# Router products between the parts of the out projection, an earlier signal behind the down products, and three of eight sums of squares on VectorE

**Profiler page.** The page is one execution under the profiler, slowest core; times in us unless marked ns, Lnnn a source line. Parts: engine busy times, 40 slices in busy tenths (PEclk is TensorE's granted clock), DMA queues, the critical chain, the costliest instruction groups (busy, mean ns, idle before and its releaser), DMA issues.

```text
span 961.6 us, 16200 instructions
## 1 busy us (share of the span) xinstructions
PE 915.7 (95%) x4984; PEld 762.4 (79%) x4985; DVE 663.6 (69%) x1145; ACT 457.4 (48%) x721; POOL 294.6 (31%) x307
## 2 busy tenths in 40 slices
PE   8899999999999899999989999999999999999886
PEld 7688788888888778888887777787887787788674
DVE  6683457575665887767788887775575776687756
ACT  7433425253443533222135776564545665575653
POOL 1300000000000010001016888354354665594524
PEclk9999999999999999999978999999999999999998
DMA  8531103021202752112648999987678796989775
GB/s 301 148 87 44 44 22 110 23 69 42 67 22 92 214 199 88 66 66 98 231 179 302 354 377 368 327 262 221 221 237 250 257 359 243 326 275 339 221 249 235
DMA packets 86199, 183.56 MB, mean 191 GB/s; under 512 B 8395, under 2 KB 29216, under 8 KB 86146
## 3 DMA queue, kind: packets, MB, share of 16 engines
q1 hardware_dynamic: 76114, 153.48, 45.6%
q0 software_dynamic: 9872, 29.32, 11.5%
q10 hardware_dynamic: 160, 0.07, 0.0%
HBM read 150.89 MB, written 31.40 MB: 190 GB/s over the span
## 4 chain that ended last, share of the span: by engine, by line
PE 83%; DVE 7%; ACT 4%; issue 3%; POOL 1%; DMA 1%; DVEq 0%; ACTq 0%; POOLq 0%; SPq 0%
PE PS L1885 20%; PE PS L1887 20%; PE PS L1886 19%; PE PS L2203 2%; PE PS L2178 2%; PE PS L2205 2%; PE PS L2153 2%; PE PS L2230 1%; PE PS L2231 1%; PE PS L2237 1%; DVE WP L590 1%; ACT junk L951 1%; PE PS L2018 1%; PE PS L2138 1%; PE PS L1992 1%
## 5 line engine op out<-in xcount | busy, mean ns | idle before, releaser
L1641 DVE TENSOR_TENSOR WL<-RAW,WH 128x2048 fp32r<-128x2048 f32 x94 | 214.0, 2290 | 48.4 <-ACT WH L1064 45.5
L1064 ACT ACTIVATE WH<-RAW 128x2048 fp32r<-128x2048 f32 x96 | 183.8, 1914 | 28.2 <-PE PS L1887 18.4
L1885 PE MATMUL PS<-WH,XH 128*128 128x512 f32 x304 | 124.5, 409 | 8.0 <-DVE YB L1816 6.0
L1887 PE MATMUL PS<-WH,XL 128*128 128x512 f32 x304 | 119.8, 394 | 0.0
L1886 PE MATMUL PS<-WL,XH 128*128 128x512 f32 x304 | 119.4, 393 | 0.0
L804 POOL TENSOR_TENSOR dst<-dst,stat 128x4 f32<-128x4 f32 x8 | 8.1, 1018 | 328.1 <-DVE dst L1602 328.1
L812 POOL TENSOR_TENSOR stat<-stat 128x1 f32<-128x1 f32 x107 | 73.1, 695 | 69.4 <-ACT YB L1174 51.1
L1885 PE MATMUL PS<-HNH,WP 128*128 128x512 f32 x208 | 84.2, 405 | 1.6 <-issue 1.6
L1887 PE MATMUL PS<-HNH,WP 128*128 128x512 f32 x208 | 81.9, 394 | 0.0
L1886 PE MATMUL PS<-HNL,WP 128*128 128x512 f32 x208 | 81.7, 393 | 0.0
L1885 PEld LDWEIGHTS PS<-WH,XH 128*128 128x128 f32 x304 | 57.4, 189 | 21.4 <-issue 11.0
(11 more groups left out here) (386 smaller groups left out, 2071.3 us busy)
## 6 DMA issues: line engine op xcount, KB each, us to landing
RAW<-in_w_gate_dram SPq DMA_DIRECT2D x32, 1024.0 KB
RAW<-in_w_up_dram SPq DMA_DIRECT2D x32, 1024.0 KB
RAW<-in_w_down_dram SPq DMA_DIRECT2D x32, 1024.0 KB
wraw<-in_w_in_dram SPq DMA_DIRECT2D x22, 512.0 KB, 4.3
XT<-in_x_dram SPq DMA_DIRECT2D x8, 512.0 KB, 7.0
vo_dram<-vo SPq DMA_DIRECT2D x16, 256.0 KB, 2.1
wout<-in_w_out_dram SPq DMA_DIRECT2D x4, 1024.0 KB, 8.0
VM<-vo_dram SPq DMA_DIRECT2D x16, 256.0 KB, 5.9
```

The lines of the kernel that those rows point to most:

```text
L1064: A(WH[:, d % SPLITS, :], RAW[:, j, :], ACT.Copy).then_inc(s_whi, 1)
L1641: V.tensor_tensor(WLS[d % SPLITS][:, :], RAW[:, TURN[d][1] if d else 0, :], WH[:, d % SPLITS, :].bitcast(fp32), ALU.subtract).then_inc(s_w ...
L1885: mm(bank, ah, bh, start=start, stop=False)
L1887: return mm(bank, al, bh, start=False, stop=stop)
```

**Timings so far.**

- median of 3 runs: 963.27 us (963.26 to 966.44)
- the profiled execution: its own time: 963.42 us
- its span in the trace: 961.6 us
- mean granted TensorE clock: 0.978 of full speed
- TensorE matmuls busy: 915.7 us (95%)
- VectorE busy: 663.6 us (69%)
- ScalarE busy: 457.4 us (48%)
- GpSimd busy: 294.6 us (31%)
- chain that ended last: PE 83%, DVE 7%, ACT 4%, issue 3%, POOL 1%, DMA 1%

**Computes.**

```python
hn = rmsnorm(x, norm_mix[l])
z = hn @ w_in[l] + b_in[l]
...
hm = mlstm_chunkwise(mq, mk, mv, mi, mf)          # 4 heads of 128, chunks of 64
...
ha = swa_sink_attention(aq, ak, av, bias_band, sinks[l])
x = x + jnp.concatenate([hm, ha], axis=-1) @ w_out[l]
x = x + hier_moe(rmsnorm(x, norm_ffn[l]), w_grp[l], b_grp[l], w_er[l], b_er[l],
                 w_gate[l], w_up[l], w_down[l])
return rmsnorm(x, norm_final)

def hier_moe(x, w_grp, b_grp, w_er, b_er, w_gate, w_up, w_down):
    grp_logits = xt @ w_grp + b_grp               # top 1 of 4 groups
    e_logits = (xt @ w_er + b_er)                 # top 2 of the 4 experts of that group
    ...
    for e in range(N_EXPERTS):
        y = (jax.nn.silu(xt @ w_gate[e]) * (xt @ w_up[e])) @ w_down[e]
        out = out + combine[:, e:e + 1] * y
```

**Patch.** Five of the eight sums of squares stay on ScalarE, three go to VectorE. In the tile loop the router's products stand between the attention part and the mLSTM part of `project`, and VectorE's logits move to just ahead of `top2`. 14 filler matmuls before the ranks and 3 of 9 after them are left out. The signal `s_dn1`, on which ScalarE empties banks 1 and 3, is given at the end of the second half's down products instead of after the first half's first bank. The last unit's number in `tab` is no longer doubled, so its second half can be small; its own code gets that path. There the gathered rows are added after the first down products (`down(4, ...)`) and not ahead of them. The code of GpSimd at the end, with its `drain`, is as it was.

```diff
+SQ_ACT = 5
+        junk_dve = at("junk_dve", aq_at + 8 * KB, [P, D])
+        s_ssq_dve, SSQ_DVE = s_set, 3
...
-            pool.wait_ge(s_ssq, NT)
+            pool.wait_ge(s_ssq, SQ_ACT)
+            pool.wait_ge(s_ssq_dve, SSQ_DVE + NT - SQ_ACT)
...
-            for i in range(NT):
+            for i in range(SQ_ACT):
                 act.wait_ge(s_xin[i], 16)
                 if i >= 1:
                     act.wait_ge(s_ssq, i)
...
             group_lo(dve, 0)
+            for i in range(SQ_ACT, NT):
+                dve.wait_ge(s_xin[i], 16)
+                if i > SQ_ACT:
+                    dve.wait_ge(s_ssq_dve, SSQ_DVE + i - SQ_ACT)
+                V.scalar_tensor_tensor(junk_dve[:, :], XT[:, i, :], 1.0, XT[:, i, :], ALU.mult, ALU.mult,
+                                       accum_out=stat[:, i:i + 1]).then_inc(s_ssq_dve, 1)
...
-                if s >= 3:
-                    dve.wait_ge(s_rl, s - 2)
-                    dve.wait_ge(s_rs2, s - 2)
-                    V.scalar_tensor_tensor(lg[:, s - 3, :], PS[:, logits_bank(s - 3), 0:20], stat[:, 13 + s:14 + s],
-                                           rbias[:, :], ALU.mult, ALU.add).then_inc(s_lg, 1)
...
                 if s >= 3:
+                    dve.wait_ge(s_rl, s - 2)
+                    dve.wait_ge(s_rs2, s - 2)
+                    V.scalar_tensor_tensor(lg[:, s - 3, :], PS[:, logits_bank(s - 3), 0:20], stat[:, 13 + s:14 + s],
+                                           rbias[:, :], ALU.mult, ALU.add).then_inc(s_lg, 1)
                     top2(s - 3)
...
-            link(V.tensor_scalar(idle_[:, :], C("u"), counts[:, 3 * NU:], -1.0, ALU.subtract, ALU.is_ge))
-            link(V.scalar_tensor_tensor(tab[:, NU:2 * NU], idle_[:, :], 1.0, counts[:, NU:2 * NU], ALU.add, ALU.mult))
+            V.tensor_copy(tab[:, NU:2 * NU], counts[:, NU:2 * NU])
...
-            def project(c, half):
+            def project(c, half, between=None):
                 if c >= 1:
                     project_attention(c, half)
+                if between is not None:
+                    logits(between)
...
+            def logits(c):
+                pe.wait_ge(s_conv, 9)
+                pe.wait_ge(s_rte, 2 * c + 2)
+                for k in range(KD):
+                    last = mm(PS[:, logits_bank(c), 0:20], row_columns(c)[:, k, :], wr[:, k, :],
+                              start=(k == 0), stop=(k == KD - 1))
+                last.then_inc(s_rl, 1)
...
-                if s >= 3:
-                    c = s - 3
-                    pe.wait_ge(s_conv, 9)
...
+                if s > NT:
+                    logits(s - 3)
                 if s == NT + 2:
                     tables(range(2 * EARLY))
                 if 1 <= s <= NT:
-                    project(s - 1, 0)
-
-            for _ in range(14):
-                mm(PS[:, 5, 0:P], ones[:, :], ident, start=True, stop=True)
+                    project(s - 1, 0, s - 3 if s >= 3 else None)
+
...
-            def second_down(j, slot, full):
+            def second_down(j, slot, full, done=0):
                 with pe.If(full > 1):
                     down(j, slot, 1, 0)
-                    down(j, slot, 1, 1)
+                    last = down(j, slot, 1, 1)
+                    if done:
+                        last.then_inc(s_dn1, done)
...
-                            mm(down_bank(1, half), both_parts, WLS[slot][:, w], start=False, stop=(f == 3))
+                            last = mm(down_bank(1, half), both_parts, WLS[slot][:, w], start=False, stop=(f == 3))
+                    if done:
+                        last.then_inc(s_dn1, done)
...
                 with pe.If(second > 0):
-                    second_down(5, 0, second)
-                down(5, 0, 0, 0).then_inc(s_dn1, 1)
+                    second_down(5, 0, second, 1)
+                with pe.If(second < 1):
+                    nc.tensor.sem_inc(s_dn1, 1)
+                down(5, 0, 0, 0)
                 down(5, 0, 0, 1).then_inc(s_wused, 1)
 
-            keep_busy(9)
+            keep_busy(6)
...
                 pe.wait_ge(s_wlo, 6 * u + j + 1)
-                with pe.If(second > 0):
-                    gate_up(par, j, slot, 1)
+                second_gate_up(par, j, slot, second)
                 gate_up(par, j, slot, 0).then_inc(s_wused, 1)
...
             last_hidden(u, 0, 1)
             last_hidden(u, 1, 0)
+            pe.wait_ge(s_wlo, 6 * u + 5)
+            pe.wait_ge(s_hlo, 2 * u + 1)
+            with pe.If(second > 0):
+                down(4, 2, 1, 0)
+                down(4, 2, 1, 1)
+            pe.wait_ge(s_ye, 2 * u + 2)
+            pe.wait_ge(s_hlo, 2 * u + 2)
+            down(4, 2, 0, 0)
+            down(4, 2, 0, 1).then_inc(s_wused, 1)
             pe.wait_ge(s_gath[0], 16 * n_loop + 64 - FEWER[0])
             with pe.If(second > 0):
                 add_rows(1)
             with pe.If(second < 1):
                 add_rows(1, alone=True)
-            pe.wait_ge(s_ye, 2 * u + 2)
             add_rows(0)
-            pe.wait_ge(s_wlo, 6 * u + 5)
...
```

More of the change, by code:

```diff
@@ L1205, in _, with both_tanh @@
             u = n_loop + 1
-            act.wait_ge(s_wused, 6 * u + 3 + SPLITS)
-            for hf in (1, 0):
-                A(SG[:, hf, :], PS[:, 2 * hf, :], ACT.Tanh, scale=0.5).then_inc(s_th, 1)
+            def both_tanh():
+                act.wait_ge(s_wused, 6 * u + 3 + SPLITS)
+                for hf in (1, 0):
+                    gate_tanh(hf).then_inc(s_th, 1)
+            second = has_second(u)
+            with act.If(second > 1):
+                both_tanh()
+            with act.If(second < 1):
+                both_tanh()
+            with act.If(second > 0):
+                with act.If(second < 2):
+                    act.wait_ge(s_wused, 6 * u + 3 + SPLITS)
+                    low_rows(2).then_inc(s_glo, 1)
+                    gate_tanh(0).then_inc(s_th, 1)
+                    act.wait_ge(s_gsum, 2 * u + GSUM + 1)
+                    A(SG[0:FEW, 1, :], HB[0:FEW, 1, :], ACT.Tanh, scale=0.5).then_inc(s_th, 1)
+                    act.wait_ge(s_wused, 6 * u + 4 + SPLITS)
+                    low_rows(3).then_inc(s_glo, 1)
             def square(c, tile):
@@ L1838, in _, with both_silu @@
             u = n_loop + 1
[L1839 to L1842, removed]
-            last_lo_piece(u, 5)
[L1844 to L1849, removed]
+            def both_silu():
+                for n, hf in enumerate((1, 0)):
+                    dve.wait_ge(s_th, 2 * u + n + 1)
+                    silu(hf).then_inc(s_sil, 1)
@@ new lines, in both_times_up @@
+            def both_times_up():
+                dve.wait_ge(s_sil, 2 * u + 2)
+                dve.wait_ge(s_gate, 32 * u + 32)
+                dve.wait_ge(s_wused, 6 * u + 4 + SPLITS)
+                for hf, bank in ((1, 3), (0, 1)):
+                    times_up(hf, bank).then_inc(s_hb, 1)
+            second = has_second(u)
+            with dve.If(second > 1):
+                both_silu()
+            with dve.If(second < 1):
+                both_silu()
+            with dve.If(second > 0):
+                with dve.If(second < 2):
+                    dve.wait_ge(s_glo, 2 * u + GLO + 1)
+                    both_rows(HB[0:FEW, 1, :], 2).then_inc(s_gsum, 1)
+                    dve.wait_ge(s_th, 2 * u + 1)
+                    silu(0).then_inc(s_sil, 1)
+                    dve.wait_ge(s_th, 2 * u + 2)
+                    dve.wait_ge(s_gsum, 2 * u + GSUM + 1)
+                    V.scalar_tensor_tensor(HB[0:FEW, 1, :], SG[0:FEW, 1, :], 1.0, HB[0:FEW, 1, :],
+                                           ALU.add, ALU.mult).then_inc(s_sil, 1)
@@ new lines, in _ @@
+            last_lo_piece(u, 5)
+            with dve.If(second > 1):
+                both_times_up()
+            with dve.If(second < 1):
+                both_times_up()
+            with dve.If(second > 0):
+                with dve.If(second < 2):
+                    dve.wait_ge(s_sil, 2 * u + 2)
+                    dve.wait_ge(s_glo, 2 * u + GLO + 2)
+                    both_rows(SG[0:FEW, 1, :], 3).then_inc(s_gsum, 1)
+                    dve.wait_ge(s_gate, 32 * u + 32)
+                    dve.wait_ge(s_gsum, 2 * u + GSUM + 2)
+                    V.scalar_tensor_tensor(HB[0:FEW, 1, :], HB[0:FEW, 1, :], gt[0:FEW, 1:2], SG[0:FEW, 1, :],
+                                           ALU.mult, ALU.mult).then_inc(s_hb, 1)
+                    times_up(0, 1).then_inc(s_hb, 1)
@@ L2329, in add_rows @@
                 for half in range(2):
-                    mm(down_bank(hf, half), ident, rows_[:, hf, 512 * half:512 * half + 512], start=True, stop=alone)
+                    mm(down_bank(hf, half), ident, rows_[:, hf, 512 * half:512 * half + 512],
+                       start=alone, stop=alone)
             last_hidden(u, 0, 1)
             last_hidden(u, 1, 0)
+            pe.wait_ge(s_wlo, 6 * u + 5)
[7 more added lines that the diff above has]
+            down(4, 2, 0, 1).then_inc(s_wused, 1)
```

**Effect.** Run time went down by 1.3%.

| | before | changed |
|---|---|---|
| median, same chip | 964.62 us (963.26 to 966.44, 4 runs) | 951.38 us (949.67 to 954.25, 4 runs) |
| ratio | | 0.9865, 95% interval 0.983 to 0.9899 |
| span of the profiled execution | 961.6 us | 947.9 us (its own time 950.19 us) |
| mean granted TensorE clock | 0.978 | 0.980 |
| TensorE matmuls busy | 915.7 us | 902.6 us |

What follows compares the result with a forecast made beforehand. TensorE was taken to bound the kernel almost everywhere the change acts, so only its idle time counted. Terms 2.9 + 7.5 + 1 + 0.6 = 12.0 us off 963.3 were given as 951.5 us, range 947.5 to 957.0.

Steps and rivals of the forecast that it cites:

- Units: Expert units: the signal comes 1.4 us earlier, so six TensorE waits for VectorE's sum, 9.5 us in all, nearly vanish; 7.5 us counted.
- The doubt that ScalarE or VectorE might be busy: Expert units: ScalarE or VectorE may be busy once or twice, so 7.5 us were counted of the 9.5 us of waits.
- Start: First stage: three squares on VectorE take 3.7 us out of ScalarE's chain; TensorE's idle 2.9 us for the diagonal can be had.
- Router's products between the projection's parts: Tile loop: moving the router's products is the same work, and TensorE has no wait there to win; no gain counted.
- Fillers: Behind the loop: VectorE waited up to 1.5 us for the ranks behind 14 fillers; 1 us counted, some paid back in clock.
- the strongest way to end slower: Routing tables: without 17 fillers TensorE at half clock some 20 us, earlier signal finds VectorE busy; about 966 us; slower 0.03.
- Last unit: Last expert unit: a small second half loses four products before and twelve of its own, but final norms set the end; 0.6 us.
- The drain: Final norms: variance ready about 938.9, GpSimd's power at 940.84 behind the gathers' drain; work saved beside it buys nothing.

**Why the prediction was right, and where a step of it was wrong.**

The main cause is the earlier signal behind the down products. The products of an expert unit's second half end in banks that the next unit writes again; ScalarE and VectorE empty them when a signal says so, and that signal came six products of the first half too late. In the kernel before, TensorE waited six times, 9.5 us in all, for VectorE's sum out of these banks. With the signal alone added to the kernel before, it took 954.47 instead of 964.44 us (ratio 0.9893, 0.9863 to 0.9923), and the stretch of the expert units, from the first to the last down product of a small second half, 265.7 instead of 273.7 us. It is 265.4 to 265.7 us in every kernel with the early signal, 273.6 and 273.7 in the two without.

**Units, 7.5 us forecast: right, measured 8.2.** The reason given was that the signal comes six products of 0.23 us earlier, 1.4 us, and six waits of about 1.6 us nearly vanish. In the traces such a product comes every 0.227 us, so that six signals that each come six products earlier are worth 8.2 us, and that is what came. The doubt that ScalarE or VectorE might be busy was needless: before each of these sums VectorE had sat idle, 27.6 us in all, and with the signal 19.4.

**Start, 2.9 us forecast: the wait was right, a second part was left out.** TensorE idled 2.9 us for the diagonal while ScalarE squared eight tiles in a chain. With three squares on VectorE that wait is gone; alone, this took 0.9969 of the time (0.9939 to 0.9999), 3 us less. The sum left out that the four products behind the idle time had taken 1.06 us each and now take 0.59 us. That is the granted clock: of its two levels, 1.2 and 2.4 GHz, the products behind the idle time had run mostly at the lower (0.71 of full speed granted from 33 to 38 us). With the squares alone the way from the product before the diagonal to the second one behind it shrank by 4.6 us, 2.9 us of wait and 1.7 us of slower products. The stretch up to the tile loop shrank by 4.2 us; that mark moves by up to 2 us between kernels with the same start.

**Router's products between the projection's parts, nothing forecast: the net came out near nothing, but the reason was wrong.** The prediction called this the same work with no wait to win. TensorE has no wait there, but its clock was not steady: in the kernel before, the granted clock was 0.91 in three of four stretches of 20 us while the matmuls were busy for all of each, and with the products moved it was 1.00 in all four. The loop takes 120.9 us in each of four profiles with the new order, and 123.9 to 128.7 us in four with the old. The Trainium skill, TensorE: Matmul & The Clock Gate, section "HAM oscillation — how this bites in real kernels", lays the lower clock to idle time of TensorE between groups of matmuls. Here it fell where the profile shows no idle time, behind eight products of only 20 columns each; as the ends of matmuls are modelled in the profile, short idle times among these products are not ruled out, and the trace neither bears the page out nor contradicts it. What the lower clock costs can be read: an estimate from the granted clock in stretches of 10 us gives 5.1 us for the kernel before, whose loop is 4.7 us longer. What the loop won came mostly back before the tables, where TensorE was no longer what the others wait for: in the changed kernel the chain leaves TensorE at 441.7 us and runs in large part over steps of VectorE, GpSimd and ScalarE, while with the order put back it stays almost wholly on TensorE up to 480.4 us; and in the changed kernel TensorE waited 2.4 us for attention rows and 3.2 us for the counts ahead of the ranks. With the order put back in the changed kernel the loop was 3.0 us longer, the stretch up to the tables 6.0 us shorter than the changed kernel's 52.9, and the time 952.74 against 951.38 us, which these runs do not tell apart.

**Fillers, 1 us forecast: not contradicted, and not resolved.** With the 17 fillers back the changed kernel took 952.4 instead of 951.38 us, inside the changed kernel's spread of 949.67 to 954.25 us, and the tables' product came 1.3 us later, where kernels with the same code up to there differ by up to 2.0 us. The fall of the clock to about half, which the prediction named as the strongest way to end slower, did come (0.63 and 0.51 of full speed from 480 to 500 us without the fillers), but it did not make the kernel slower. That the fillers would pay back in clock was not seen: they held it at 0.81 instead of 0.51 between 490 and 500 us, and nothing was gained by it, most likely since VectorE's chain of small operations sets the pace there: in the changed kernel it is busy 8.31 and 9.09 us of the two 10 us from 480 to 500.

**Last unit, 0.6 us forecast: this step failed; the small half won nothing.** The prediction counted the 16 products of 0.23 us that a small second half leaves out, and let them buy little because the final norms set the end. It did not look at what a small half adds: a copy of the low rows and their sum. In ScalarE's queue the copy stood ahead of the next piece of down weights and waited 2.56 us for TensorE; VectorE's part of that piece, 2.29 us, then stood ahead of the sum. TensorE waited 6.5 us instead of 0.8, and its transposes behind that ran at 0.42 instead of 0.27 us. The end then hung on the last unit's down products and no longer on the final norms, so that premise failed too. With the half full again the stretch behind the last small down product of the units ahead took 73.6 us, against 75.0 to 75.6 us in three kernels with the small half; the times, 950.82 and 951.38 us, are not told apart. With the piece put ahead of the copy it took 73.1 us, with a wait of 3.2 us, and the kernel 948.14 us. The prediction gave no term to the other change of this unit, the gathered rows added behind the first down products: TensorE waited 1.7 us for them before and not at all after. That move was not run by itself, so its share stays open. The Trainium skill, TensorE: Matmul & The Clock Gate, section "Architectural detail: the array is 16× 32×32, not 1× 128×128", calls the queues of ScalarE and VectorE strictly first in, first out; the 2.56 us that ScalarE's piece stood behind a waiting copy, and VectorE's sum behind its part of the piece, agree with it.

**The drain.** That work saved beside GpSimd's drain buys nothing was right as a bound: the first power of the final norm came 12.86 us behind the gathers before the change, and 12.98 and 13.00 us in the two kernels whose last unit is quick again. In the changed kernel it did not bind: VectorE was later, at 14.34 us.

**The sum.** 12.0 us were forecast (963.3 less 12.0 is 951.3 us, and not the 951.5 us that the prediction gives), 13.2 came by the medians and 13.7 by the spans: 8.2 for the units, 4.2 for the start, 1.9 for the loop, the ranks and the tables together, less 0.6 in the rest. So the total is near the forecast by the two terms that were reasoned from a wait; that it is not further off is in part luck, as the clock behind the diagonal and in the tile loop was left out, and the last unit's small half won nothing.

**What to carry to other kernels.**

Where an engine waits for a chain (signal, copy, sum, bank free), count the work that the releasing engine does between the last write to the bank and the signal: moving a signal ahead of unrelated products is worth their whole length at each wait that is at least as long, provided that the engines of the chain sit idle ahead of it. Leaving out matmuls in a unit pays only if the shorter path's additional steps on ScalarE and VectorE do not queue behind waiting work; look at the order in each in-order queue, not only at TensorE's sum. Before a stage that is fully busy is called unwinnable, read its granted clock as well as its waits, and then see whether the engines behind it can use the time: here they could not.

**What the runs showed of the hardware that was not expected.**

- TensorE's granted clock fell (0.91 over 20 us) in stretches where its matmuls were busy for all 20.00 us; with eight router products of 20 columns moved between groups of products of 512 columns it stayed at 1.00 from 340 to 450 us in all four profiles with the new order. The fall comes behind the router's products; which property of the old order brings it was not isolated, and VectorE's logits were moved together with them.
- GpSimd went on 12.85 to 13.01 us after its last gather's span in the five profiles in which it waited for nothing else, with a drain between. Which part is the drain's own was not measured by itself.
- The tile loop with the old order took 123.9 to 128.7 us in four profiled executions of four kernels that differ only outside it, and 120.9 us in all four with the new order.
